# Keys in halves of the heads, search passes moved into the chunk loop, first products ordered by operand

**Profile.** One profiled execution on the slowest core, in us unless ns is written; L12 is line 12 of the kernel. 1 busy time (PEld: TensorE's weight loads), 2 busy tenths in 40 slices (PEclk: granted clock), 3 DMA queues, 4 the chain that ended last, 5 costly groups with the idle time before them and its releaser, 6 DMA issues.

```text
span 2081.4 us, 37859 instructions
## 1 busy us (share of the span) xinstructions
PE 2015.0 (97%) x15611; PEld 1815.1 (87%) x15611; DVE 1067.4 (51%) x1271; ACT 731.2 (35%) x962; POOL 49.2 (2%) x65
## 2 busy tenths in 40 slices
PE   7999989999988999999999999999999999999996
PEld 7999766578864666679999999999999999999996
DVE  5655976468772431044445554445544445444444
ACT  4333201432222211044444444444444444333332
POOL 1000002200000000000000000000000000000000
PEclk9999999999996999999999999999999999999998
DMA  5544357334564688954446554444444444545553
GB/s 230 179 159 159 111 186 175 88 116 135 165 238 177 238 325 337 365 191 162 161 166 213 192 183 165 161 163 170 171 162 161 165 172 161 193 161 165 165 166 115
DMA packets 95559, 378.12 MB, mean 182 GB/s; under 512 B 26098, under 2 KB 35954, under 8 KB 68082
## 3 DMA queue, kind: packets, MB, share of 16 engines
q1 hardware_dynamic: 70738, 346.88, 47.6%
q0 software_dynamic: 4736, 18.80, 2.8%
q10 hardware_dynamic: 20000, 11.28, 2.0%
HBM read 359.30 MB, written 17.58 MB: 181 GB/s over the span
## 4 chain that ended last, share of the span: by engine, by line
PE 86%; DVE 4%; DMA 3%; SPq 3%; issue 2%; ACT 1%; DVEq 0%; ACTq 0%
PE ps L1011 13%; PE ps L1012 13%; PE ps L1013 13%; PE ps L448 13%; PE ps L966 5%; PE ps L967 5%; PE ps L968 5%; PE ps L482 2%; PE ps L483 2%; PE ps L484 2%; DMA arena<-in_kT 2%; PE ps L873 2%; PE ps L922 1%; SPq L359 1%; SPq L360 1%
## 5 line engine op out<-in xcount | busy, mean ns | idle before, releaser
L1922 DVE TENSOR_TENSOR weights_lo<-ring,weights_hi 128x2048 fp32r<-128x2048 f32 (+1 forms) x152 | 305.7, 2011 | 284.8 <-ACT weights_hi L1445 284.8
L1012 PE MATMUL ps<-h_lo,weights_hi 128*128 128x288 f32 x1408 | 416.1, 296 | 0.0
L1011 PE MATMUL ps<-h_hi,weights_hi 128*128 128x288 f32 x1408 | 414.6, 294 | 0.4 <-DVE weights_lo L1922 0.4
L1013 PE MATMUL ps<-h_hi,weights_lo 128*128 128x288 f32 x1408 | 412.5, 293 | 0.0
L448 PE MATMUL ps<-hT,ring 128*128 128x288 f32 x1472 | 386.5, 415 | 0.0
L1445 ACT ACTIVATE weights_hi<-ring 128x2048 fp32r<-128x2048 f32 (+1 forms) x152 | 257.1, 1691 | 365.8 <-PE ps L1013 353.1
L448 PEld LDWEIGHTS ps<-hT,ring 128*128 128x128 f32 x1472 | 275.9, 192 | 79.2 <-issue 6.5
L1013 PEld LDWEIGHTS ps<-h_hi,weights_lo 128*128 128x128 f32 x1408 | 265.1, 188 | 0.0
L1011 PEld LDWEIGHTS ps<-h_hi,weights_hi 128*128 128x128 f32 x1408 | 264.2, 188 | 0.7 <-DVE weights_lo L1922 0.7
L1012 PEld LDWEIGHTS ps<-h_lo,weights_hi 128*128 128x128 f32 x1408 | 264.4, 188 | 0.1
L1011 PE MATMUL ps<-act_hi,weights_hi 128*128 128x288 f32 x704 | 208.4, 296 | 0.0
(11 more groups left out here) (346 smaller groups left out, 2974.4 us busy)
## 6 DMA issues: line engine op xcount, KB each, us to landing
ring<-in_wst SPq DMA_DIRECT2D x209, 1024.0 KB, 4.9
ring<-in_wdn SPq DMA_DIRECT2D x64, 704.0 KB, 4.1
arena<-in_kT SPq DMA_DIRECT2D x64, 512.0 KB, 7.2
arena<-in_v SPq DMA_DIRECT2D x64, 512.0 KB, 5.7
arena<-chunk_ar_bk ACTq DMA_DIRECT2D x24, 256.0 KB, 3.9
arena<-in_ki SPq DMA_DIRECT2D x64, 64.0 KB, 1.9
arena<-in_xT SPq DMA_DIRECT2D x4, 592.0 KB, 6.7
hT<-in_xT POOLq DMA_DIRECT2D x1, 2304.0 KB, 14.4
```

Source lines behind the costliest of these rows:

```text
L1011: mm(out, W_HI[:, (u - U_FF) % 2, w], hi, start=start, stop=False)
L1012: mm(out, W_HI[:, (u - U_FF) % 2, w], lo, start=False, stop=False)
L1013: return mm(out, W_LO[:, u % 4, w], hi, start=False, stop=stop)
L1922: tt(W_LO[:, u % 4, 0:m], raw, W_HI[:, at, 0:m].bitcast(F32), ALU.subtract).then_inc(sem("w_split"), 1)
```

**Starting point.**

| | kernel before |
|---|---|
| median of 3 runs | 2079.43 us |
| profiled execution, its own time | 2083.24 us |
| its span in the profile | 2081.4 us |
| TensorE (PE) busy | 2015.0 us (97%) |
| VectorE (DVE) busy | 1067.4 us (51%) |
| ScalarE (ACT) busy | 731.2 us (35%) |
| mean granted TensorE clock | 0.979 |
| moved by DMA | 378.12 MB, 182 GB/s |

**Task.**

```python
h = _rmsnorm(x, p['g_mix'])
proj = h @ p['w_in']
qa, ka, va, qi, ki, wi, ga, gb = _split_last(proj[..., :N_IN_A], COLS_A)
# indexer scores -> top-k keys per query (64 of 256 for the prompt, 256 of 1028 for a sample token)
# o_a: softmax attention over the selected keys; the samples' keys and values lie in pages of 128
#      tokens (cache_k, cache_v, 8 pages a sequence, named by page_table)
# o_b, wkv: RWKV-7 recurrence over the tokens, a state of 16 heads x 64 x 64
mixed = jax.nn.sigmoid(ga) * (o_a @ p['w_pa']) + jax.nn.sigmoid(gb) * (o_b @ p['w_pb'])
x = x + mixed @ p['w_o']
h2 = _rmsnorm(x, p['g_ffn'])
x = x + (jax.nn.silu(h2 @ p['w_gate']) * (h2 @ p['w_up'])) @ p['w_down']
```

**Change tried.** Keys: from the second sequence on, each page is loaded as two transfers, one for each half of the heads, and scored by halves, each half with its own signal; a sequence's page numbers are read once for both. The second sequence is scored at step 2 instead of 1. Search: the last chunk now runs the last prompt pass and forms the masks; chunks 0 and 4 to 6 take a fifth sample pass. The store of the values is issued before the chunk loop. First units: the three kinds of product run in groups, by the operand they need; the sums of squares go to four column strips at once, half of the squares move from GpSimd to ScalarE, and a square root of one column is taken at the start.

```diff
-        KSTEP = {0: 0, 1: 1, 4: 2, 7: 3, 9: 4, 11: 5, 13: 6, 15: 7}
+        KSTEP = {0: 0, 2: 1, 4: 2, 7: 3, 9: 4, 11: 5, 13: 6, 15: 7}
...
+            def keys_of(b):
+                return [sp.value_load(ptab[0:1, b * NPG + p:b * NPG + p + 1], min_val=0, max_val=POOL - 1)
+                        for p in range(NPG)]
+            def k_half(pages, half, p0=0, p1=NPG):
+                w = slice(half * HA // 2 * P, (half + 1) * HA // 2 * P)
+                for p in range(p0, p1):
+                    sp.dma_start(KP[1][p // 2][:, p % 2, w], kT_d[bass.ds(pages[p], 1)].rearrange(
+                        "a p n -> p (a n)")[:, w]).then_inc(sem(f"k_in{half}"), 16)
...
             sp.wait_ge(sem("chunk_done"), NCH + 1)
-            k_pages(1, 0, 4)
-            units(U_GA + 3, U_GA + 4, unit)
+            sp.wait_ge(sem("k_in0"), 16 * NPG)
+            pages = keys_of(1)
+            k_half(pages, 0, 0, 4)
+            k_half(pages, 1, 0, 4)
             sp.wait_ge(sem("wkv_out"), 16 * 2)
             sp.wait_ge(sem("rope_out"), 2 * HA)
-            k_pages(1, 4, 6)
-            k_pages(1, 6, NPG)
+            k_half(pages, 0, 4, 6)
+            k_half(pages, 1, 4, 6)
+            sp.wait_ge(sem("ss_done"), 2)
+            k_half(pages, 0, 6, NPG)
+            k_half(pages, 1, 6, NPG)
+            units(U_GA + 3, U_GA + 4, unit)
             for b in range(2, NB):
-                k_pages(b)
+                pages = keys_of(b)
+                for half in range(2):
+                    sp.wait_ge(sem("ss_done"), 2 * b - 1 + half)
+                    k_half(pages, half)
...
# TensorE, the first units
+            def first_part(u, part, g0, g1, start=False, stop=False):
+                w, h = {"hh": (W_HI1, H_HI1), "hl": (W_HI1, H_LO1), "lh": (W_LO, H_HI1)}[part]
+                slot = u % 4 if part == "lh" else u % 2
+                for k in range(4 * g0, 4 * g1):
+                    ins = mm(ps[u % 2][:, 0:NX], w[:, slot, k * P:(k + 1) * P], h[:, k, :],
+                             start=(start and k == 0), stop=(stop and k == 4 * g1 - 1))
+                if stop:
+                    ins.then_inc(sem("unit_read"), 1)
             def squares_group(g):
                 pe.wait_ge(sem("squares"), g + 1)
-                for k in range(4 * g, 4 * g + 4):
-                    ins = mm(ps[7][:, 0:NT], ONE1, SQ[:, k, :], start=(k == 0), stop=(k == KT - 1))
+                for j in range(4):
+                    ins = mm(ps[7][32 * j:32 * j + 32, 0:NT], ONE1[:, 0:32], SQ[:, 4 * g + j, :], start=(g == 0),
+                             stop=(g == 3), skip_group_check=True)
...
+            def squares_partial():
+                pe.wait_ge(sem("squares"), 5)
+                mm(ps[7][:, 0:NT], ONE1, SQ[:, 0, :], start=True, stop=True).then_inc(sem("squares_summed"), 1)
...
-            first_unit(0, 0, 0)
+            pe.wait_ge(sem("first_high"), 1)
+            for g in range(2):
+                pe.wait_ge(sem("first_h_high"), 5 * (g + 1))
+                first_part(0, "hh", g, g + 1, start=True)
+            for g in range(2):
+                pe.wait_ge(sem("first_h_split"), 5 * (g + 1))
+                first_part(0, "hl", g, g + 1)
+            pe.wait_ge(sem("first_h_high"), 5 * 3)
+            first_part(0, "hh", 2, 3)
+            pe.wait_ge(sem("first_split"), 1)
+            first_part(0, "lh", 0, 3)
+            pe.wait_ge(sem("first_h_high"), 5 * 4)
+            first_part(0, "hh", 3, 4)
+            first_part(0, "lh", 3, 4)
+            for g in (2, 3):
+                pe.wait_ge(sem("first_h_split"), 5 * (g + 1))
+                first_part(0, "hl", g, g + 1, stop=(g == 3))
+            pe.wait_ge(sem("first_high"), 2)
+            first_part(1, "hh", 0, 4, start=True)
             squares_group(2)
             squares_group(3)
-            first_unit(1, 0, 0)
-            first_unit(2, 0, 0)
+            first_part(1, "hl", 0, 2)
+            squares_partial()
+            first_part(1, "hl", 2, 4)
+            pe.wait_ge(sem("first_split"), 2)
+            first_part(1, "lh", 0, 4, stop=True)
+            pe.wait_ge(sem("first_high"), 3)
+            pe.wait_ge(sem("bank_free"), 3)
+            first_part(2, "hh", 0, 4, start=True)
+            first_part(2, "hl", 0, 4)
+            pe.wait_ge(sem("first_split"), 3)
+            first_part(2, "lh", 0, 4, stop=True)
...
# TensorE, attention
-            pe.wait_ge(sem("vrows_out"), 4)
...
-                if n == 1:
-                    pe.wait_ge(sem("vrows_out"), 6)
+                if n < 2:
+                    pe.wait_ge(sem("vrows_out"), 1 + 2 * n)
...
-                pe.wait_ge(sem(f"k_in{b % 2}"), 16 * NPG * (b // 2 + 1))
+                if b == 0:
+                    pe.wait_ge(sem("vrows_out"), 6)
...
-                for h in range(HA):
-                    for j in range(4):
-                        ins = mm(ps[7][32 * j:32 * j + 32, 0:2 * P], QZH[:, h, :],
-                                 KP[b > 0][j][:, :, h * P:(h + 1) * P], start=False, stop=(h == HA - 1),
-                                 skip_group_check=True)
-                ins.then_inc(sem("ss_done"), 1)
+                for half in range(2):
+                    pe.wait_ge(sem("k_in0" if b == 0 or half == 0 else "k_in1"),
+                               16 * NPG * (b if half and b else b + 1))
+                    for h in range(half * HA // 2, (half + 1) * HA // 2):
+                        for j in range(4):
+                            ins = mm(ps[7][32 * j:32 * j + 32, 0:2 * P], QZH[:, h, :],
+                                     KP[b > 0][j][:, :, h * P:(h + 1) * P], start=False, stop=(h == HA - 1),
+                                     skip_group_check=True)
+                    ins.then_inc(sem("ss_done"), 1)
...
# ScalarE
+            act.wait_ge(sem("dve_chain"), 1)
+            fn(ROWSUM[:, 0, :], ONE1[:, 0:1], ACT.Sqrt)
             act.wait_ge(sem("prm_in"), 16)
...
             first_high(1)
+            act.wait_ge(sem("squares"), 2)
+            for g in (2, 3):
+                fn(SQ[:, 4 * g:4 * g + 4, :], XT[:, 4 * g:4 * g + 4, 0:NT], ACT.Square).then_inc(sem("squares"), 1)
...
             stage_inverse(0)
             values(0)
+            act.wait_ge(sem("bank_free"), U_VKQ + 2 + HA)
+            act.dma_start(o_v, VA).then_inc(sem("v_out"), 16)
...
                 chunk(n, at_tile + 29 * n)
-            act.dma_start(o_v, VA).then_inc(sem("v_out"), 16)
...
# VectorE
             dve.wait_ge(sem("squares_summed"), 1)
-            ts(RSX[:, 0:NT], ps[7][:, 0:NT], 1.0 / DM, EPS, ALU.mult, ALU.add).then_inc(sem("mean_sq"), 1)
-            first_low(2, 3)
+            cp(SQ[:, 0, :], ps[7][:, 0:NT]).then_inc(sem("squares"), 1)
+            dve.wait_ge(sem("squares_summed"), 2)
+            ts(RSX[:, 0:NT], ps[7][:, 0:NT], 1.0 / (32 * DM), EPS, ALU.mult, ALU.add).then_inc(sem("mean_sq"), 1)
...
-                largest()
+                last = n == NCH - 1
+                if last:
+                    prompt_largest()
+                else:
+                    largest()
...
-                largest()
+                if last:
+                    ch(ts(MP, SCP, -2e38, NEG, ALU.is_gt, ALU.mult))
+                    ch(tt(MP, MP, c_("negtri").rearrange("p (a n) -> p a n", n=SEQ), ALU.add))
+                else:
+                    largest()
...
-                largest()
-                if n < NCH - 1:
+                if not last:
+                    largest()
                     prompt_largest()
+                if 4 <= n < NCH - 1:
+                    largest()
...
-            prompt_largest()
-            ch(ts(MP, SCP, -2e38, NEG, ALU.is_gt, ALU.mult))
-            ch(tt(MP, MP, c_("negtri").rearrange("p (a n) -> p a n", n=SEQ), ALU.add))
```

More of the change, by code:

```diff
@@ L372, in _, with first_keys @@
             ki_pages(3)
[L373 to L381, removed]
+            def first_keys(p0, p1):
+                for p in range(p0, p1):
+                    page = sp.value_load(ptab[0:1, p:p + 1], min_val=0, max_val=POOL - 1)
+                    sp.dma_start(KP[0][p // 2][:, p % 2], kT_d[bass.ds(page, 1)].rearrange(
+                        "a p n -> p (a n)")).then_inc(sem("k_in0"), 16)
+            def keys_of(b):
[3 more added lines that the diff above has]
+                w = slice(half * HA // 2 * P, (half + 1) * HA // 2 * P)
+                for p in range(p0, p1):
+                    sp.dma_start(KP[1][p // 2][:, p % 2, w], kT_d[bass.ds(pages[p], 1)].rearrange(
+                        "a p n -> p (a n)")[:, w]).then_inc(sem(f"k_in{half}"), 16)
             units(U_VKQ + 9, U_GA + 1, unit)
             sp.wait_ge(sem("wkvs_out"), 16)
-            k_pages(0, 0, 4)
+            first_keys(0, 4)
             units(U_GA + 1, U_GA + 2, unit)
-            k_pages(0, 4, NPG)
+            first_keys(4, NPG)
             units(U_GA + 2, U_GA + 3, unit)
@@ L409, in _ @@
             v_pages(0)
-            sp.wait_ge(sem("ss_done"), NB)
```

(41 more changed lines are left out.)

**Forecast.** TensorE was taken to bound the kernel, busy 2015.0 of 2081.4 us. The terms 6 + 6 + 5 + 2 + 2 = 21 us, taken as 20, gave 2079.4 - 20 = 2059 us, 8 in 10 between 2043 and 2073.

**After the run.** The kernel now needs 1.8% less time.

The changed kernel takes 2042.68 us (median of 4 runs, 2041.93 to 2043.91) against 2079.51 us before (2072.51 to 2082.71): a ratio of 0.9822, 95% interval 0.9800 to 0.9844, 36.8 us less. The time lies 0.3 us under the lower end of the range. The two profiled executions lie 39.3 us apart (spans of 2081.4 and 2042.1 us), so shares read from the traces add up to a little more than the medians differ.

A forecast was written before the change was run, and what follows sets the result against it.

The forecast's parts named there:

- TensorE bounds: Whole kernel: TensorE is busy 2015.0 of 2081.4 us, so only part of 66 us idle, plus low clock, can be won.
- The first unit's products by arriving operand: At the start: high-by-high products need only ScalarE's copies and start some 6 us sooner; counted as 6 us.
- The store off the chain, and the search's last passes into the loop: Turn to attention: the 9.84 us store starts before the chunk loop, VectorE's last passes no longer follow it; 6 us.
- The second sequence's keys one step later: Turn to attention: keys come one step later in TensorE's order, so most of the longest wait goes; 5 us.
- The clock after the gaps: After the gaps: the clock is 0.50 with TensorE wholly busy; rising a few us sooner brings some 2 us back.
- The key loop: Loading half the heads while the other half is scored takes at most 5 us of key waits; counted as 2 us.
- The way to slower: Key loads: 56 more issues on SyncE make 29 us; all on the chain, 2088 us; slower given 0.04.

**Why the prediction missed by its sizes.**

The kernel was forecast at 2059 us, 20 us faster, in a range of 2043 to 2073 us; it takes 2042.68 us, 36.8 us faster. The direction and the places were right; the gain was nearly twice what was said.

**The main cause.** The largest part lies in the first steps of attention, from the end of the chunk loop to the first pieces of gate units: 78 us before, 53 us after. Of these 25 us, 10.4 are idle time that TensorE no longer has, and 14.6 are busy time: the same products, at a granted clock of 0.97 instead of 0.76. Before, TensorE ran the gate products (of the recurrence's gate, in steps 3 and 4 of attention) wholly busy at 0.50, which is 1.2 GHz, for over 20 us, after waits of 5.9 us on a store, 5.1 us on keys and 1.5 us on ScalarE. After the change 1.1 us on keys and 1.8 us on another copy of ScalarE's are left of such waits, and the gate products run at 1.00.

That the busy time is the clock's, the traces show. That the waits bring the low clock is supported by two experiments, without a rule. The old kernel with only the second sequence scored one step later took 2067.07 us instead of 2080.54, 13.5 us less, where the wait was 5.1 us; its runs of 2062 to 2067 us had a mean clock of 0.984, its one run of 2078.5 us one of 0.979. Over the whole span 0.005 of clock is some 10 us (an estimate from these clocks), and the wait makes up the rest. And the changed kernel with the whole key part undone (the step, whole pages, the place of the wait on keys, the place of ScalarE's square) took 2061.64 us: the waits came back, and the clock fell again in the gate products. In the changed kernel with only that step undone (2048.33 us), or with only ScalarE's square put back one step earlier (2042.07 us), the gate products kept full clock.

Two things stay open. In the kernel with the key part undone the low clock in the gate products lasted some 7 us instead of some 24, and busy time in the first steps rose by 2.8 us only, not by 14.6; what made it last in the kernel before is not shown. And in the run of 2078.5 us the clock fell while TensorE was busy, so a wait right ahead isn't needed. Whether the gate products themselves, half of which use 32 rows of the array, have a part in it was not tested.

The Trainium skill, "TensorE: Matmul & The Clock Gate", section "What's actually happening", says that the slow clock is the default and that activity releases it, with 1.2 and 2.4 GHz as its two states. The trace agrees on the levels: windows of 3 us read 0.50 or 1.00, and values between where it turns. On the release the trace differs: from 656 to 677 us TensorE was busy without a gap, and its clock stayed at 0.50.

**Step by step.**

- *TensorE bounds, so only its idle time and the low clock are to be won.* Right in the main: idle time fell by 19.3 us, busy time by 20.0 us. Of the busy time 2.8 us are neither, but the squares, which take less of it.
- *The first unit's products by arriving operand: 6 us.* Right in kind, and nearly in size: the last chunk's state products start at 602.3 us instead of 610.0, so 7.7 us. Of these, the waits on VectorE's low halves give 4.6 us (6.7 to 2.1), less than the 6, and the squares 2.8, which had no price of their own. The squares in four column strips take 1.11 us for 16 passes, where 16 passes took 3.88 us. The Trainium skill, "TensorE: Matmul & The Clock Gate", "Part 3: Packing small matmuls — row/col tiling", describes products in separate column groups as running at once. The trace agrees, with 3.5 times less time.
- *The store off the chain, and the search's last passes into the loop: 6 us.* The size came out, 6.1 us (attention's first mask product starts at 612.4 us instead of 626.3, less the 7.7 us from ahead), but by luck, as it was not the store: with it put back alone the kernel took 2039.30 us, no slower. There the store needed 4.5 us and left 2.2 us ahead of the key loads; before, it took 9.84 us when four pages of keys had left 0.8 us ahead of it. Which of the later keys, the moved search and the new order of the copies brings the 6.1 us was not tested one by one.
- *The second sequence's keys one step later: 5 us.* Right as to the wait: it fell from 5.1 to 1.1 us, and with the step undone 5.8 us of wait came back. The 5.7 us of time that came back with it (2048.33 us) are not clear of noise, as its four runs reach from 2040.75 to 2052.12 us.
- *The clock after the gaps: "if it rises a few us sooner, some 2 us come back".* This is the step that failed most: it gave 14.6 us. The row at 0.50 with TensorE wholly busy was read as ten microseconds that would end a little sooner. It was part of some 24 us at half clock, of which about half, 12 us, is its price (an estimate from the two clocks), and it went away altogether; of two shorter falls ahead of it, one was left.
- *The key loop: 2 us, at most 5.* This step failed too, in size and in reason. It gave 8 us: 4.5 of idle time (4.97 to 0.51 us) and 3.5 of busy time, at a clock of 1.00 instead of 0.97. Whole pages instead of halves cost 2.6 us by the medians, not clear of noise, and the loop with whole pages has 0.9 us of key waits; what hides most of the waits is that the wait on keys now stands behind 1.2 us of other products, a line of the diff that the sum left out. With that line undone too, together with the step and the square, the loop's key waits were 5.4 us.
- *The way to slower, 56 more issues on SyncE at 0.51 us apart, 29 us.* It didn't come. The 0.51 us is read wrongly, as it lies between an issue and the start of its transfer, though the spacing is close to it: 16 half pages took 9 to 10 us to issue where 8 pages took 4 to 5. But they go out under TensorE's work, and no wait on keys is left in the key loop.

**What to carry to other kernels.**

Where a stretch shows a clock of 0.50 with TensorE busy, add up how long it lasts, and count half of that as what the low clock costs; the waits ahead of it may be worth more than their length, as moving one scoring step, which shortened a wait of 5.1 us, was worth 13.5. A wait placed behind products that don't need the data can be hidden by them: behind 1.2 us of products a sequence, 5.0 us of key waits became 0.9. And a long transfer on the chain may be long because of what was issued just before it: look at the queues' order before moving it.

**What the runs showed of the hardware.**

- Once at half clock, TensorE can stay there while busy: from 656 to 677 us in the kernel before; with the key part of the change undone the clock came back after some 7 us among the same products.
- The clock can also fall while TensorE is busy: with the second sequence's step alone changed, the window from 651 to 654 us was wholly busy and its mean clock 0.81, and the next read 0.50.
- Executions of one kernel differ by the clock: 2062.04 and 2078.52 us at mean clocks of 0.984 and 0.979 with that step alone changed, 2073.10 and 2090.26 us at 0.982 and 0.972 in the kernel before.
- The same 1152 KB store took 4.5 us where the key pages of another queue were issued 2.2 us after it, and 9.84 us where four of them had been issued 0.8 us before it.
